# Where the last queries of a background stage run: in the closing slots of the group before, or ahead of them

### What does this kernel compute?

```python
def reference(x, c, ...):
    mod = silu(c) @ w_ada + b_ada                      # 6 rows of D = 1024
    h = modulate(rmsnorm(x, norm1_g), shift1, scale1)  # x: 1024 tokens
    qa, ka, va, qb, kb, vb, ga, gb = split(h @ w_in)
    y_sb = stick_breaking_attention(qa, ka, va)        # 8 heads of 64
    y_sw = sliding_window_sink_attention(qb, kb, vb, sinks)
    merged = sigmoid(ga) * (y_sb @ sb_proj) + sigmoid(gb) * (y_sw @ sw_proj)
    x = x + gate1 * (merged @ w_out)
    h2 = modulate(rmsnorm(x, norm2_g), shift2, scale2)
    x = x + gate2 * peer_ffn(h2)
    return rmsnorm(x, final_g)

def peer_ffn(h):                                       # by blocks of 128 tokens
    q = h @ w_q                                        # 8 heads x 2 halves x 128
    sub_s = q . sub_keys                               # 128 keys for each half
    top_s, top_i = top_k(sub_s, 16)
    best_s, best_j = top_k(all 16 x 16 sums of the two halves, 16)
    experts = ids of the best                          # of 16384
    act = gelu(h . expert_u[experts])
    return sum(softmax(best_s) * act * expert_v[experts])
```

### Which lines change?

Before, one table spans all slots: the background of group g + 1 without its last 12 steps is spread evenly by planned cost up to 20 slots before the end of group g; steps 0 to 8 of the 12 take every second slot of these 20, and steps 9 to 11 the first three slots of the next group. After, each group has its own table: the whole background, last queries included, is spread over the slots up to 20 before the group's end, and the 20 closing slots hold none. The first five slots still take the 12 steps that are left of the first group's own queries. `pieces_at` is also made per group: the steps of heads 2 and 3 of a group's first block, of which some lay in the last four slots of the group before, now all lie at or behind the group's first slot; for the very first block they lie at or behind slot 2. The five engine programs take their steps from these tables in the same way; of those hunks the two of VectorE's program are shown, and the others make the same edit.

```diff
@@ -184,7 +184,7 @@
 
 
 EARLY_QUERIES = 6
-LATE_QUERIES = 18 - EARLY_QUERIES
+LATE_QUERIES = [3, 3, 2, 2, 2]
 
 
 def early_slots():
@@ -192,29 +192,22 @@
     return 25 + KT + 2 * blocks_of(0) + 2 + EARLY_QUERIES
 
 
-def slots_at():
-
-    out = [0] * (NB * HEADS * 8)
-    begin = 0
-    for h, k in enumerate((3, 3, 2, 2, 2)):
-        out[h] = k
-        begin = h + 1
-    for g in range(1, NG):
-        w = plan(g)[:-LATE_QUERIES]
-        end = GROUPS[g][0] * HEADS * 8 - LEAD
-        total, done, sofar = sum(w), 0, 0.0
-        for h in range(begin, end):
-            until = total * (h + 1 - begin) / (end - begin)
-            while done < len(w) and sofar + w[done] <= until + 1e-6:
-                sofar += w[done]
-                done += 1
-                out[h] += 1
-        out[end - 1] += len(w) - done
-        for k in range(LATE_QUERIES):
-            begin = end + 2 + 2 * k if k < LEAD // 2 - 1 else end + LEAD + k - LEAD // 2 + 1
-            out[begin] += 1
-        begin += 1
-    return out
+def slots_at(g):
+
+    w = plan(g)
+    late = LATE_QUERIES if g == 1 else []
+    span = blocks_of(g - 1) * HEADS * QUARTERS * 2 - LEAD - len(late)
+    total, out, done, sofar = sum(w), list(late), 0, 0.0
+    for h in range(span):
+        until = total * (h + 1) / span
+        k = 0
+        while done < len(w) and sofar + w[done] <= until + 1e-6:
+            sofar += w[done]
+            done += 1
+            k += 1
+        out.append(k)
+    out[-1] += len(w) - done
+    return out + [0] * LEAD
 
 
 
@@ -225,14 +218,19 @@
 HALF_QUADS = 2 * 4 * 2
 
 
-def pieces_at():
-
+def pieces_at(g):
+
+    a, b = GROUPS[g]
     out = {}
     for i, (blk, h0, h1) in enumerate(PIECES):
-        first = (blk * HEADS + h0) * 8
-        for k in range(14) if i else ():
-
-            out.setdefault(2 + k * 7 // 13 if i == 1 else first - LEAD + k, []).append((i, k))
+        first = (blk - a) * HEADS * 8 + h0 * 8
+        if i == 0 or blk < a or first < 0:
+            continue
+        if blk > b or (blk == b and h0 > 0) or (g > 0 and blk == a and h0 == 0):
+            continue
+        for k in range(14):
+            out.setdefault(max(2 if blk == 0 else 0, first - LEAD + k), []).append((i, k))
+
     return out
 
 
@@ -1559,9 +1562,11 @@
                     next(rest)
                 for k in range(14):
                     step(0, k)
-                background = spans(rest, *(mixer(g) for g in range(1, NG)))
                 for g in range(NG):
                     a, b = GROUPS[g]
+                    background = spans(rest if g == 0 else (), mixer(g + 1)) if g + 1 < NG else None
+                    rate = slots_at(g + 1) if g + 1 < NG else None
+                    steps = pieces_at(g)
                     for at in range((b - a) * HEADS * 8):
                         quad = a * HEADS * 4 + at // 2
                         blk, hq = quad // 32, at % 64
@@ -1571,10 +1576,11 @@
                             drain(blk - 1)
                         if hq in (2, 3, 4) and blk:
                             final(blk - 1, hq - 2)
-                        for piece, k in steps.get(a * HEADS * 8 + at, ()):
+                        for piece, k in steps.get(at, ()):
                             step(piece, k)
-                        for _ in range(rate[a * HEADS * 8 + at]):
-                            next(background)
+                        if background is not None:
+                            for _ in range(rate[at]):
+                                next(background)
                 drain(NB - 1)
                 for k in range(3):
                     final(NB - 1, k)
...
```

More of the change, by code:

```diff
@@ L390, in build @@
         with nc.Block() as block:
-            rate, steps = slots_at(), pieces_at()
             @block.sync
```

### What does the profiler show before the change?

How to read it: one execution, slowest core, us unless ns; L and a number is a source line. 1 busy time by engine, 2 the same in 40 slices (tenths; PEclk the granted TensorE clock), 3 DMA queues, 4 the chain that set the end, 5 groups by cost and what they waited for, 6 DMA issues and landing times.

```text
span 3500.4 us, 40808 instructions
## 1 busy us (share of the span) xinstructions
PE 2275.2 (65%) x13784; PEld 1209.3 (35%) x13784; DVE 2137.7 (61%) x4890; ACT 1125.7 (32%) x3079; POOL 1168.7 (33%) x1033
## 2 busy tenths in 40 slices
PE   7788658896996765787787878576433333333333
PEld 5646544443552433343334444233211111111111
DVE  1111676756556787766677565678766666656654
ACT  2210136644321223675563322222211121122111
POOL 0000123432332333443344333343344434444443
PEclk9889879997997887898888889788755655655656
DMA  6263779997999999999999899999899999999997
GB/s 243 82 245 122 251 275 395 406 367 267 368 418 377 388 361 376 418 401 401 400 415 411 333 380 418 420 406 364 308 421 421 407 398 421 421 397 403 421 421 310
DMA packets 206838, 1265.20 MB, mean 361 GB/s; under 512 B 24779, under 2 KB 30955, under 8 KB 75556
## 3 DMA queue, kind: packets, MB, share of 16 engines
q0 software_dynamic: 147616, 1074.03, 75.9%
q1 hardware_dynamic: 59012, 188.57, 14.8%
HBM read 1247.28 MB, written 15.22 MB: 361 GB/s over the span
## 4 chain that ended last, share of the span: by engine, by line
DMA 31%; PE 20%; DVE 18%; issue 5%; ACT 5%; DVEq 0%; POOL 0%; POOLq 0%; SPq 0%; ACTq 0%
DMA ring<-in_uv,idx 29%; PE pb L887 8%; DVE ring L1514 7%; PE pb L813 3%; PE pb L820 1%; PE pb L740 1%; ACT L929 1%; DVE kidx L1427 1%; DVE zone L1429 1%; DVE kidx L1433 1%; ACT wts L1146 1%; DVE vals L1431 1%; PE pb L833 1%; DMA wst<-in_w_all 1%; PE pb L710 1%
## 5 line engine op out<-in xcount | busy, mean ns | idle before, releaser
L602 POOL DMA_INDIRECT ring<-in_uv,idx x1024 | 1165.6, 1138 | 2299.0 <-PE pb L887 1705.4
L1514 DVE CUSTOM_DVE_ANT_0 ring<-h2r,ring 128x1024 f32<-128x1024 f32 x1024 | 1233.8, 1222 | 668.8 <-DMA ring<-in_uv,idx 663.9
L887 PE MATMUL pb<-ring,wts 128*32 128x256 f32 x8192 | 748.4, 528 | 1001.2 <-ACT wts L1146 1001.1
L887 PEld LDWEIGHTS pb<-ring,wts 128*32 128x32 f32 x8192 | 307.9, 144 | 1415.5 <-ACT wts L1146 1155.1
L1143 ACT ACTIVATE gl<-dots 128x4 f32<-128x4 f32 x256 | 52.5, 205 | 1328.7 <-DVE dots L1514 1328.0
L929 ACT ACT_TABLE_LOAD x233 | 298.9, 1283 | 4.8 <-PEq L1661 0.7
L1146 ACT ACTIVATE wts<-gm,gl 128x32 f32<-128x32 f32 x1024 | 245.1, 310 | 8.4
L867 PE MATMUL pb<-zone,wst 128*128 128x384 f32 (+1 forms) x768 | 243.8, 473 | 0.8 <-ACT zone L1092 0.8
L867 PEld LDWEIGHTS pb<-zone,wst 128*128 128x128 f32 x768 | 150.2, 201 | 88.4 <-issue 23.1
L813 PE MATMUL pb<-hT,wst 128*128 128x384 f32 x512 | 177.1, 503 | 0.7 <-ACT ys L1060 0.7
L1267 DVE SCALAR_TENSOR_TENSOR zone<-pb,zone 128x384 f32<-128x384 f32 (+2 forms) x120 | 57.1, 476 | 156.8 <-ACT zone L983 155.0
(11 more groups left out here) (173 smaller groups left out, 2621.8 us busy)
## 6 DMA issues: line engine op xcount, KB each, us to landing
wst<-in_w_all SPq DMA_DIRECT2D x148, 512.0 KB, 8.2
ring<-in_w_all SPq DMA_DIRECT2D x50, 512.0 KB, 10.7
ring<-in_w_ada SPq DMA_DIRECT2D x48, 512.0 KB, 8.5
h2r<-h_scratch SPq DMA_DIRECT2D x128, 128.0 KB, 7.7
ring<-in_uv,idx POOLq DMA_INDIRECT x1024, 14.8
ys<-mod_scratch SPq DMA_DIRECT2D x9, 512.0 KB, 19.2
zone<-in_x SPq DMA_DIRECT2D x8, 512.0 KB, 4.4
hT<-in_x SPq DMA_DIRECT2D x8, 512.0 KB, 11.9
```

The source lines that it names most:

```text
L602: pool.indirect_dma_start(ring[:, n % RING, :], None, uv, bass.IndirectOffsetOnAxis(ap=idx4[:, piece % 2, col:col + 1], axis=0)).then_inc( ...
L887: m = pe.matmul(pb[32 * f:32 * f + 32, 6 + q // 2, (q % 2) * 256:(q % 2 + 1) * 256], wts[:, n % WBUFS, :], ring[:, n % RING, D + 256 * f:D ...
L1514: dve.tensor_tensor_reduce(u, h2r[:, q, :], u, 1.0, 0.0, ALU.mult, ALU.add, dots[:, n % 16:n % 16 + 1]).then_inc(dots_done, 1)
```

### How long did it take before?

| | before |
|---|---|
| median of 3 runs | 3502.45 us (3502.17 to 3503.54) |
| profiled execution, its own time | 3502.17 us |
| its span | 3500.4 us |
| PE busy | 2275.2 us (65%) |
| DVE busy | 2137.7 us (61%) |
| ACT busy | 1125.7 us (32%) |
| POOL busy | 1168.7 us (33%) |
| bytes moved by DMA | 1265.20 MB, mean 361 GB/s |
| mean granted TensorE clock | 0.785 of full speed |

### What was predicted before the run?

Gathers and background share the time, with TensorE and DMA nearly full in the first group and VectorE limiting the queries. Savings of 74 us against costs of 62, 35 and 2 gave +25 us: 3527 us, range 3478 to 3572.

### Faster or slower?

Slower: a run takes 2.4% more time than it did.

The changed kernel takes 3586.36 us (3578.49 to 3599.27), the kernel before 3502.66 us: 1.0243 times as long (95% interval 1.0206 to 1.0279), 84 us slower. The execution profiled here has a span of 3583.9 us against 3500.4 us.

The account below looks back on a forecast made before the run.

Parts of the forecast that it names:

- Without background a gather costs 2.5 us, with DMA full: Gathers with no background beside them: 60/24 = 2.5 us each, DMA full at 421 GB/s.
- The queries leave the closing slots, which gives 37 us a group, 74 in all: Closing and next first slots: 40 gathers at 2.5 us instead of 3.4 save 37 us per group, 74 in all.
- Packed into the dense stretch, the queries cost 62 us in the first group and 35 us in the second: Dense stretch: 12 moved queries cost nearly all of their 62 us in the first group, some 35 in the second.
- VectorE, with its top-16 searches, is the limit where the queries run: Where queries ran, 64 gathers took 220 us, 3.4 us each, VectorE the limit; one query costs it 5.2 us.
- TensorE was called full in the first group: First group's dense stretch: background fills TensorE, 52.9 to 60.0 us of 60, with DMA at 0.98 to 1.00.
- The second group loses less, as TensorE has slack there: Second group's dense stretch: slack on TensorE but searches bunched on VectorE, so moved queries cost some 35 us.
- the prediction's terms (35 on, 37 off): Second group: squeezed-in queries add some 35 us, gathers freed of queries save 37 us.
- The bunched piece steps add 2 us: A group's first slot: the piece steps bunched there add perhaps 2 us.
- The way to the other side: Dense stretch overlaps added work with gathers: queries cost 20 us a group, 3468 us in all; chance of faster 0.27.

### Why was the prediction wrong: the direction held, the cost of packing was sized too small?

The gathers of expert rows run in slots, two a slot. Between them the engines run the background, the mixer of the next group: stick-breaking attention, window attention, merge, output projection, and 16 queries with their top-16 searches. The closing slots are the last 20 of a group, the dense stretch is all that lies ahead of them.

The main cause of the 84 us: with the last 12 query steps packed ahead of the closing slots, every background stage gets fewer gathers beside it, but does not end earlier in proportion. Beside the first group's gathers the background took 813.6 us with 240 gathers before and 745.1 us with 196 after: 44 gathers less saved 68.5 us, 1.6 us each. The 42 gathers left behind it then took 125.0 us by themselves, 3.0 us each. With this one background packed and nothing else changed, the kernel took 3566.49 us against 3500.72 us, 66 us more. The other background packed alone cost 29 us and the new places of the piece steps alone 10 us; the three sum to 105 us, and no run shows where the other 21 us stay when they stand together.

- **Without background a gather costs 2.5 us, with DMA full.** Held. In the first group's closing slots the changed kernel takes 2.6 us a gather (40 gathers in 102.9 us), in the second's 2.5 us (100.7 us), and over the last 367 gathers both kernels average 2.6 us (951.1 and 953.2 us).
- **The queries leave the closing slots, which gives 37 us a group, 74 in all.** Nearly right. The closing 40 gathers went from 126.8 to 102.9 us and from 127.1 to 100.7 us, and the 16 gathers behind them from 58.7 to 53.8 and from 56.0 to 45.9 us: 65 us in all. The old rate of 3.4 us a gather had been taken from one stretch (64 gathers in 220 us) that also holds the searches of four earlier queries; over the closing slots it was 3.2 us.
- **Packed into the dense stretch, the queries cost 62 us in the first group and 35 us in the second.** This is the step that failed. The dense stretches grew by 93.5 and 49.4 us. The prediction took VectorE's time for 12 queries, 62 us, as what could be added at most. But packing also takes slots from every other stage: in the merge stage TensorE was busy 148.96 of 149 us before and 147.65 of 148 us after, though VectorE began 44 and 36 gathers there and GpSimd issued 44 and 40. Four to eight gathers had been carried there for nothing, and each cost 2.5 to 3 us once pushed out. The window stage was no shorter either (128.1 and 129.7 us), while its DMA share fell from 0.80 to 0.66. The price of a denser background is the gathers it displaces, each at its cost alone, less what the stage gets shorter.
- **VectorE, with its top-16 searches, is the limit where the queries run.** Right, and shown for the packed query stage: with the searches of the packed background cut to a third and all matmuls kept, the stage fell from 149.1 to 117.9 us, DMA rose from 0.86 to 1.02 of full, and the kernel fell from 3566.49 to 3531.29 us. How much less they cost before, spread over nearly twice the slots and with DMA at 0.97 to 0.99, no run separates; with these searches and half of the merge gates' and query projections' matmuls left out, the kernel with nothing packed was 24 us faster. The size of a query was also taken too small: summed busy times gave 5.2 us of VectorE for a query of three blocks, but one top-16 starts 2.15 us after the other, so a query takes 6.5 us and 12 take 77 us, not 62. TensorE's 4.1 us for a query, from 8 matmuls, was misread: 16 records belong to a query, 5.4 us of busy time. The stretch from 2460 to 2520 us of the kernel before, with DMA at 0.75, was read as lying behind the last queries, but their searches run up to 2510 us. The searches bunch up at the end: in the changed kernel the first 33 us behind the last query matmul run with DMA at 0.53 until VectorE has worked them off, so even the empty slots begin late.
- **TensorE was called full in the first group because it was busy 53 to 60 us of 60.** For merge this came true, as its time did not move. The Trainium skill, Perfetto Trace Analysis, section Identifying the Most-Contended Engine, warns that matmul busy time says little of how near TensorE is to its limit, as matmuls are pipelined, and asks for the share of the weight loads. This case bears the warning out in part: weight loads were busy 82.96 of 148 us where matmuls showed 147.65, and with the merge gates' matmuls halved (and the query work cut) in the packed kernel TensorE fell to 113.80 of 136 us while the stage got only 12 us shorter. So a second limit lay close below TensorE. What that is, no run settled.
- **The second group loses less, as TensorE has slack there.** Right in sign: its merge stage got 22 us shorter (193.9 to 172.0 us) with 8 gathers less, where in the first group it got 1 us shorter. But packed alone it cost 29 us, where the prediction's terms (35 on, 37 off) gave -2 us; 48 gathers less saved 1.8 us each and 43 cost 2.7 us each behind.
- **The bunched piece steps add 2 us.** Small, but not 2: with only their places changed the kernel took 3511.01 us, 10 us more.
- **The way to the other side, that the dense stretch would overlap the added work as VectorE had 20 us of 60 free.** Did not happen. In the packed query stage VectorE was busy 116.66 of 149 us and DMA still fell to 0.86. The streams are in order, and a run of searches holds back the dots, then the weights, the sums and the next gathers: ScalarE waited up to 16.6 us for the dots. A slot with one query step took VectorE 8.7 us for two gathers, 4.4 us each against the 2.5 us of DMA. The free time was also less than it looked: with the 0.4 us of idle gaps inside each of the 39 top-16 searches of that window, VectorE was taken for some 133 of 149 us, an estimate. A free third of an engine, averaged over a long stretch, is no room where every slot holds more work than its two gathers leave time for.

The cause was also tested from the side of the work. With half of the merge gates' and query projections' matmuls and two thirds of the searches left out, packing the same background cost 40 us (3477.12 to 3517.26 us) and not 66. In the query stage, then DMA-bound both ways, 20 gathers less saved 2.9 us each. So 26 of the 66 us went with the work left out, and the new order of the steps alone does not make them. Of the 40 us that are left, merge makes an estimated 10 to 22: 4 to 9 gathers less, by the count taken, saved nothing there (134.1 and 136.0 us) and cost 2.5 us each behind. What makes the rest stays open.

### What carries over to other kernels?

When two streams of work are interleaved, price a shift of one against the other by displaced items: what each saves where it leaves (little, in a stage that the other stream bounds) and what it costs where it lands (its full price, alone). Cut the trace into the stages of the background and write down time and items for both kernels; a stage whose time does not move when its items change carries them for nothing, and should carry as many as it can. Count them at one and the same engine, as a gather that is issued in one stage may be used in the next. Price a run of dependent steps from start to start and not by its summed busy times. Spread lumpy work of an in-order engine over the stretch that is bound by something else, as long as its consumers allow, instead of clearing that stretch for it.

### What did the runs show that was not expected?

- Merge with a quarter of TensorE's busy time taken out (147.65 to 113.80 us) shortened by 12 us only, with the DMA share at 0.97 and TensorE waiting some 13 us for weights.
- The gathers behind a packed background do not run at the full rate at once: DMA was at 0.53 for 33 us, 1.00 after that.
- The changed kernel spreads wider from run to run (3578.49 to 3599.27 us) than the kernel before did beside it (3502.17 to 3503.54 us). In later runs the kernel before itself spread from 3492.58 to 3510.53 us, so the difference may mean little, and no run says more.
